# Entry of a chunked-attention and short-convolution kernel: last tile of the first block in halves, first weight casts on other engines, exponential table per head pair

## The diff under test

The fourth tile of block 0 is loaded as two 128x512 halves, each with its own statistics dependency, and normalised half by VectorE and half by ScalarE. The small table `cst` is declared after the x tiles. The first two weight casts may go to GpSimd or VectorE, no longer to ScalarE; the others stay as they were. `etab` is tracked as eight pieces, its zeroed corner set per head pair. In the scheduler the DMA time assumed for a transpose goes from `1.2 / DMA_MB` (3.87 us per MB) to `TR_MB` (7.6 us per MB). `FRAC0` equals `FRAC`, and `CHAIN` is False, so the `chain` branch does nothing.

```diff
+TR_MB = 7.6
...
-                dmaq = max(dmaq, s + 0.15) - n["mb"] * 1.2 / DMA_MB
+                dmaq = max(dmaq, s + 0.15) - n["mb"] * TR_MB
...
     load_tile(0, 0)
+    for t in range(1, TPB - 1):
+        load_tile(0, t)
+    for k in range(2):
+        P.dma("sp", lambda e, k=k: e.dma_start(
+            out=xs[:, TPB - 1, k * 512:(k + 1) * 512], in_=x_d[TPB - 1][:, k * 512:(k + 1) * 512]),
+            "xh%d" % k, writes=["xs%dh%d" % (TPB - 1, k)], mb=0.25)
+        P.nodes[-1]["chain"] = CHAIN
     P.dma("sp", lambda e: e.dma_start(out=cst[:], in_=cst_d), "cst", writes=["cst"], mb=0.02)
-    for t in range(1, TPB):
-        load_tile(0, t)
+    P.nodes[-1]["chain"] = CHAIN
...
-                reads=xn1 + ["nrc"], writes=["etab"], us=t_act(256, 1))
-        P.op("pool", lambda e: e.memset(etab[64:128, :, 0:64], 0.0), writes=["etab"], us=0.5)
+                reads=xn1 + ["nrc"], writes=["etab%d" % h], us=t_act(256, 1))
+            if h % 2:
+                P.op("pool", lambda e, h=h: e.memset(etab[64:128, h - 1:h + 1, 0:64], 0.0),
+                     writes=["etab%d" % (h - 1), "etab%d" % h], us=0.2)
...
-        P.any_op({"pool": (lambda e: e.tensor_copy(out=dst, in_=v), 1.25),
-                  "act": (lambda e: e.activation(out=dst, in_=v, func=AF.Copy), 1.05)}, reads=br, writes=[res])
+        copy = lambda e: e.tensor_copy(out=dst, in_=v)
+        P.any_op({"pool": (copy, 1.25), "dve": (copy, 1.2)} if nbuf[0] < 3 else {
+            "pool": (copy, 1.25), "act": (lambda e: e.activation(out=dst, in_=v, func=AF.Copy), 1.05)},
+            reads=br, writes=[res])
...
-             reads=["xs%d" % s], writes=["stats0_%d" % u], us=0.7)
+             reads=["xs%dh%d" % (s, k) if b == 0 and t == TPB - 1 else "xs%d" % s],
+             writes=["stats0_%d" % u], us=0.7)
...
+        if b == 0 and t == TPB - 1:
+            half = ["xs%d" % s, "xs%dh0" % s, "xs%dh1" % s]
+            P.op("dve", lambda e: e.tensor_scalar(
+                out=v[:, 0:512], in0=xs[:, s, 0:512], scalar1=mv0[:, u, 0:1], scalar2=rstd0[:, u:u + 1],
+                op0=ALU.subtract, op1=ALU.mult),
+                reads=half + ["mv0_%d" % u, "rstd0_%d" % u], writes=[vr + "a"], us=0.6)
+            P.op("act", lambda e: e.activation(out=v[:, 512:D], in_=xs[:, s, 512:D], func=AF.Identity,
+                                               bias=nmr0[:, t:t + 1], scale=rstd0[:, u:u + 1]),
+                 reads=half + ["nmr0_%d" % t, "rstd0_%d" % u], writes=[vr + "b"], us=t_act(512, 2))
+            return
...
-            reads=rs + ["etab"], writes=rs, us=t_dve(2 * n, 2.0) + 0.06)
+            reads=rs + ["etab%d" % (2 * pair), "etab%d" % (2 * pair + 1)], writes=rs, us=t_dve(2 * n, 2.0) + 0.06)
```

More of the change, by code:

```diff
@@ L35 @@
 FRAC = 0.5
+FRAC0 = 0.5
+CHAIN = False
 BEFORE = 14
@@ L129, in schedule @@
         succ = [[] for _ in nodes]
+        link = 1e9
         for k in range(len(nodes) - 1, -1, -1):
@@ L134, in schedule @@
             n["alap"] -= n.get("early", 0.0)
+            if n.get("chain"):
+                n["alap"] = min(n["alap"], link)
+                link = n["alap"] - n["mb"] / DMA_MB
             for d in n["deps"]:
@@ L458, in load_tile @@
         P.dma("sp", lambda e: e.dma_start(out=xs[:, s, :], in_=x_d[n]), "xl%d" % s, writes=["xs%d" % s])
+        if b == 0:
+            P.nodes[-1]["chain"] = CHAIN
     load_tile(0, 0)
+    for t in range(1, TPB - 1):
[5 more added lines that the diff above has]
+        P.nodes[-1]["chain"] = CHAIN
     P.dma("sp", lambda e: e.dma_start(out=cst[:], in_=cst_d), "cst", writes=["cst"], mb=0.02)
-    for t in range(1, TPB):
-        load_tile(0, t)
+    P.nodes[-1]["chain"] = CHAIN
     P.op("pool", lambda e: e.memset(ident[:], 0.0), writes=["ident"])
@@ L590, in second_affine @@
     def second_affine(kc):
[L591 to L594, removed]
+        v = xnT[:, 1, kc, :]
+        P.any_op({"dve": (lambda e: e.tensor_scalar(
+                      out=v, in0=v, scalar1=g0T[:, kc:kc + 1], scalar2=b0T[:, kc:kc + 1],
+                      op0=ALU.mult, op1=ALU.add), 0.4)},
+                 reads=["cst"] + ["xnT1_%d" % t for t in range(TPB)], writes=["xnT1k%d" % kc])
         P.nodes[-1]["early"] = 6.0 - 0.4 * kc
@@ L616, in ln0_res_a @@
         xr = ["xs%d" % s]
+        halves = ["xs%dh0" % s, "xs%dh1" % s] if b == 0 and t == TPB - 1 else []
         P.op("dve", lambda e: e.scalar_tensor_tensor(
@@ L619, in ln0_res_a @@
             op0=ALU.subtract, op1=ALU.mult),
-            reads=xr + ["mv0_%d" % u, "ag0"], writes=xr, us=1.28)
+            reads=xr + halves + ["mv0_%d" % u, "ag0"], writes=xr, us=1.28)
     def ln0_res_b(b, t):
@@ L644, in first_T @@
                     v[:, kc * 128:(kc + 1) * 128], ident[:]),
-                    reads=[vr, "ident"], writes=[tb[kc][1]], us=0.1)
+                    reads=[vr + ("" if t < TPB - 1 else "a" if kc < 4 else "b"), "ident"],
+                    writes=[tb[kc][1]], us=0.1)
             warm({1: 12, 2: 8}.get(t, 0))
@@ L691, in unit_q @@
     def unit_q(b, p):
+        assert b == 0 or scored[p] == (b - 1, 2 if (b - 1) % nbs else 1)
         assert b == 0 or all((b, t) in acts for t in range(TPB))
@@ L715, in unit_za @@
             out=gate[:, b % 2, t, :], in0=tz[:], scalar=1.0, in1=mm[i][:, :], op0=ALU.add, op1=ALU.mult),
-            reads=["tz", "mm%d" % i], writes=["gate%d_%d" % (b % 2, t)], us=0.69)
+            reads=["tz", "mm%d" % i], writes=["gate%d_%d" % (b % 2, t)] + (["gate1_3a", "gate1_3b"] if b == 1 and t >= 2 else []), us=0.69)
     tzb = [(tz[:], ["tz"]), (tz2[:], ["tz2"])]
@@ L981, in qk_batch @@
         bank = [2, 0, 1] if len(batch) == 3 else [0, 1]
+        for pair in {f[0] for f in batch}:
+            scored[pair] = (b, scored[pair][1] + 1 if scored.get(pair, (-1, 0))[0] == b else 1)
         for x, (pair, grp) in zip(bank, batch):
@@ L1018, in qk_batch @@
                     near_bias(pair, j)
+    scored = {}
     biased = {}
@@ L1198, in block @@
                 at(z, lambda two=mine[:2]: qk_batch(two, b))
-            z += FRAC * S
+            z += (FRAC if b else FRAC0) * S
             z = place(units, z, p * S + 8)
```

## The computation

```python
def reference(x, ln0_g, ln0_b, w_in, rel_bias, conv_w, conv_b, w_out, ln_g, ln_b):
    x = layer_norm(x, ln0_g, ln0_b)          # (32, 2048, 1024) float32
    for l in range(DEPTH):                   # DEPTH = 1
        h = mixer_layer(x, w_in[l], rel_bias[l], conv_w[l], conv_b[l], w_out[l])
        x = layer_norm(ALPHA * x + h, ln_g[l], ln_b[l])
    return x

def mixer_layer(x, w_in, rel_bias, conv_w, conv_b, w_out):
    proj = jnp.einsum('bsd,de->bse', x, w_in)                     # w_in 1024 x 4096
    q, k, v, z_a, bg, cg, h, z_c = jnp.split(proj, 8, axis=-1)    # 512 wide each
    y_att = chunk_attention(heads(q), heads(k), heads(v), rel_bias) * jax.nn.silu(z_a)
    y_conv = short_gated_conv(bg, cg, h, conv_w, conv_b) * jax.nn.silu(z_c)
    return jnp.einsum('bse,ed->bsd', jnp.concatenate([y_att, y_conv], -1), w_out)
```

## Where the time went without the edit

| what | value |
|---|---|
| time, median of 3 runs | 1301.56 us (1301.37 to 1301.79) |
| profiled execution | 1301.55 us, span 1299.9 us |
| TensorE, VectorE, ScalarE, GpSimd busy | 1267.5, 967.2, 743.3, 513.2 us |
| TensorE busy in 0 to 22 us | 9.33 us |
| TensorE busy in 60 to 80 us, mean granted clock | 15.85 us, 0.97 |
| the same in 80 to 100 us | 19.72 us, 0.86 |
| the same in 160 to 1260 us | 1099.69 us, 1.00 |
| DMA busy share in 22 to 26, 60 to 80, 160 to 1260 us | 1.01, 1.07, 0.27 |

### Profiler output for the unedited kernel

One profiled execution on the slowest core, in us unless ns is written; L12 is line 12 of the kernel. 1 busy time (PEld: TensorE's weight loads), 2 busy tenths in 40 slices (PEclk: granted clock), 3 DMA queues, 4 the chain that ended last, 5 costly groups with the idle time before them and its releaser, 6 DMA issues.

```text
span 1299.9 us, 27403 instructions; the slowest of 8 cores (1298.3 to 1299.9 us)
## 1 busy us (share of the span) xinstructions
PE 1267.5 (98%) x8316; PEld 597.5 (46%) x8316; DVE 967.2 (74%) x1772; ACT 743.3 (57%) x1091; POOL 513.2 (39%) x769
## 2 busy tenths in 40 slices
PE   6989999999999999999999999999999999999996
PEld 3434444444444444444444444444444444444443
DVE  2479976878777696776877777787777868868487
ACT  5765565665545565565654556565564565656562
POOL 2455442533334352443533434443344333424233
PEclk9989999999999999999999999999999999999998
DMA  9994323312233322223213223223223213232022
GB/s 289 321 241 123 88 72 86 90 42 74 74 83 91 90 63 53 83 75 87 82 37 87 78 78 90 60 72 67 82 81 90 68 48 85 74 86 58 10 74 74
DMA packets 126000, 117.15 MB, mean 90 GB/s; under 512 B 103200, under 2 KB 103200, under 8 KB 125728
## 3 DMA queue, kind: packets, MB, share of 16 engines
q1 hardware_dynamic: 125856, 115.40, 31.8%
HBM read 57.69 MB, written 33.55 MB: 70 GB/s over the span
## 4 chain that ended last, share of the span: by engine, by line
PE 94%; DMA 3%; POOL 1%; SPq 1%; ACT 1%; issue 1%; DVE 0%; POOLq 0%; DVEq 0%; ACTq 0%
PE mm L673 33%; PE sc L673 16%; PE mm L684 13%; PE mm L787 12%; PE sc L989 6%; PE sc L1045 5%; PE sc L684 4%; PE sc L787 4%; DMA xs<-w_in 3%; PE mm L856 0%; SPq L587 0%; POOL xs L956 0%; PE sc L856 0%; DMA xnT<-xhb 0%; ACT PT L1002 0%
## 5 line engine op out<-in xcount | busy, mean ns | idle before, releaser
L673 PE MATMUL mm<-xnT,w_in_sb 128*128 128x512 bf16 x2072 | 505.0, 380 | 5.7 <-POOL w_in_sb L511 4.0
L1002 ACT ACTIVATE PT<-sc 128x1024 bf16<-128x1024 f32 (+1 forms) x288 | 270.0, 1002 | 124.1 <-PE sc L989 123.1
L673 PEld LDWEIGHTS mm<-xnT,w_in_sb 128*128 128x128 bf16 x2072 | 195.6, 98 | 204.3 <-issue 19.3
L673 PE MATMUL sc<-xnT,w_in_sb 128*128 128x512 bf16 x1000 | 247.1, 379 | 0.0
L1045 PE MATMUL sc<-vA,PT 128*128 128x65 bf16 x2240 | 203.2, 193 | 1.9 <-DVE PT L1029 1.8
L1045 PEld LDWEIGHTS sc<-vA,PT 128*128 128x128 bf16 x2240 | 149.3, 97 | 109.3 <-issue 3.5
L1063 POOL TENSOR_TENSOR pvs<-pvs,rden 128x256 f32<-128x256 f32 x128 | 125.4, 980 | 161.3 <-DVE rden L1062 85.7
L1029 DVE TENSOR_TENSOR PT<-PT,etab 128x512 bf16<-128x512 bf16 (+1 forms) x304 | 119.8, 404 | 87.4 <-ACT PT L1002 83.3
L684 PE MATMUL mm<-w_in_sb,xnT 128*128 128x512 bf16 x768 | 183.9, 379 | 0.0
L787 PE MATMUL mm<-w_out_sb,yT 128*128 128x512 bf16 x720 | 174.2, 379 | 0.0
L673 PEld LDWEIGHTS sc<-xnT,w_in_sb 128*128 128x128 bf16 x1000 | 93.9, 98 | 102.5 <-issue 7.9
(11 more groups left out here) (120 smaller groups left out, 1487.3 us busy)
## 6 DMA issues: line engine op xcount, KB each, us to landing
xs<-x SPq DMA_DIRECT2D x64, 512.0 KB, 4.7
out<-xs SPq DMA_DIRECT2D x60, 512.0 KB, 3.1
xs<-w_in SPq DMA_DIRECT2D x20, 512.0 KB, 12.7
g1bc_sb<-w_in SPq DMA_DIRECT2D x4, 512.0 KB, 12.7
b1bc_sb<-w_in SPq DMA_DIRECT2D x4, 512.0 KB, 14.4
vA<-w_in SPq DMA_DIRECT2D x4, 512.0 KB, 14.0
yT<-ytok SPq DMA_TRANSPOSE x128, 2.3
out<-xs SPq DMA_DIRECT2D x8, 256.0 KB, 2.1
```

The source lines that it names most:

```text
L673: P.op("pe", lambda e, i=i, kc=kc: e.matmul(mm[i][:, :], lhsT=w_in_sb[:, kc, c0:c0 + 128], rhs=xnT[:, sl, kc, :], start=(kc == 0), stop=(k ...
L1002: P.op("act", lambda e, x=x, sp=sp, w=w: e.activation(out=PT[:, sp, :, 0:w], in_=sc[x][:, :, 0:w], func=AF.Exp, scale=0.125), reads=scr[x] ...
```

## On the chip

The edit hardly moved the run time (+0.20%).

| | before | after |
|---|---|---|
| median of all 16 runs | 1302.38 us (lowest 1301.36) | 1305.32 us (lowest 1303.28) |
| ratio after to before | | 1.0020, interval 1.0012 to 1.0028 |
| profiled execution, span of its slowest core | 1301.55, 1299.9 us | 1305.52, 1304.0 us |
| spans of the eight cores | 1298.3 to 1299.9 us | 1299.3 to 1304.0 us |

The change made the kernel slower by 0.2%. Five of the eight cores stayed within 0.7 us of the slowest span of before; cores 0, 2 and 6 (1304.0, 1302.3, 1300.9 us) are those that lie furthest out, and the slowest core is the time.

A forecast was written before the change was run, and what follows sets the result against it. The weight stream was taken to bound the first 100 us, TensorE the rest. A gain of 0 to 0.5 us at the start and near 3 us at the last input weight led to 1298.4 us, range 1294.8 to 1301.8.

The forecast's parts named there:

- Nothing of the change can pay between 160 and 1260 us, since TensorE idles 0.31 us there.: 160 to 1260 us: TensorE bounds the kernel and idles 0.31 us, so the change can gain nothing there.
- The start comes 2 us earlier and loses it again to the weight queue.: Kernel start: first projection 2 us before 18.43 us, then TensorE waits for a queued weight near 32.94 us; counted 0 to 0.5 us.
- The load of the last input weight moves, and half of a 5.7 us hole comes back.: Last input weight, issued at 71.11 us: reordered loads recover about half of a hole costing 5.7 us, near 3 us.
- The other side: Last input weight issued later still behind longer transposes: hole twice as long, about 1306 us; slower by over 0.2% had chance 0.06.

## Review

### Why the prediction was wrong

The kernel was forecast at 1298.4 us, faster, and came out 0.2% slower: 1305.32 us against 1302.38, ratio 1.0020 (1.0012 to 1.0028).

**The main cause.** Every core lost about 5 us between 150 and 1273 us, where TensorE had had next to no idle time, and 3.6 us of it is the cost of instruction fetches that now fall on transposes of x by DMA for which TensorE waits next. Instructions reach the engines by DMA packets, of 16 KB for TensorE and 8 KB for the others, and for ScalarE, VectorE and GpSimd the count of instructions sets when they come. Without such a packet beside it no transpose of x took over 3.39 us; with one, up to 4.90 us in the changed kernel. In each block of 512 tokens one pair of transposes has almost no time to spare, and five such pairs met a fetch (0.40, 0.70, 0.54, 1.56 and 0.40 us).

With waits that are already fulfilled put into ScalarE, VectorE and GpSimd alone, order unchanged, four of the five steps went away and the loss fell from 5.06 to 3.17 us; the fifth, which met a packet of TensorE's stream, stayed, and went away when TensorE's stream was shifted as well. With TensorE's stream shifted in the kernel before, the cores of one execution differed: three met a fetch at one pair and waited 1.2 to 1.4 us there, and five met it 1 us after the landing and did not wait.

The order of instructions has a part in it too. Most of these pairs had some 0.6 us to spare in the kernel before and none in the changed one, which by itself costs at most 0.2 us in a block but lets a delay of 0.4 to 0.6 us through. How much of the 3.6 us the old margins would have saved was not tried; for three of the five pairs, 1.34 us together, they were larger than the delay.

The Trainium skill, "DMA: Bandwidth & Descriptors", section "Queues, rings and completion order", counts refills among the traffic of a runtime-internal row of the DMA rings, row 14, and says that a DMA engine takes turns between rows a whole packet at a time. The trace agrees in part: the 8 KB packets are on queue 14, but TensorE's 16 KB packets are on queue 8, and the transpose that took 4.90 us was delayed by 1.7 us, more than the packet's own 0.92 us.

**"Nothing of the change can pay between 160 and 1260 us, since TensorE idles 0.31 us there."** This is the step that failed. That TensorE has no idle time to give says that nothing can be gained; it does not say that nothing can be lost. I read it as a stretch that a change of the first 100 us leaves alone, and put the loss at nothing, where 5.06 us was measured.

**"The start comes 2 us earlier and loses it again to the weight queue."** The second half held: the gate projections behind that weight began at 32.77 us instead of 32.94. The first was mis-sized: 0.38 us for 2 us between the slowest cores, and nothing in the median of the eight. VectorE took 1.41 us for half a tile, and ScalarE's half waited behind it, its scale being computed on VectorE after that half.

**"The load of the last input weight moves, and half of a 5.7 us hole comes back."** The mechanism was right in its origin and wrong in its place. TensorE waited 3.99 us for the last input weight in the core that I read, and I expected the new load order to give about 3 us of that back. The weight was still issued behind block 1's first two transposes, and the hole stayed at 1.7 to 3.6 us, 1.9 us in the median of the cores before and after. What the scheduler's new transpose time moved was the load of the second affine table, behind the second two transposes; that removed a wait for VectorE's affine of block 1, 1.6 to 4.3 us on seven of eight cores before and gone on all eight after, and gone too with the transpose time changed alone. With it went a stretch at a lower granted clock: from 80 to 90 us it was 0.73 to 0.83 on six cores before, and 0.72 and 0.87 on two after, 1.00 on the others. Work at 110 us was 2.9 us or more early on six cores; that this is near the 3 us that I forecast is luck, since another wait gave it.

**The slowest core.** In the median of the cores 3.5 us gained by 110 us and 5.06 us lost after it leave work 1.55 us later. The time is that of the slowest core, and in the profiled run the two slowest, 0 and 2, had little of the gain (0.1 and 1.6 us at 110 us). Their hole was 3.60 and 3.08 us, and after it eight matmuls took 3.57 and 3.41 us; where it was 2.03 us or less they took 1.89. Mean granted clock from 80 to 100 us, core 0 and then core 1:

```profile
80.00:100.00 20.00, 19.57 (x105) 8.50 (x108) 18.28 (x28) 14.46 (x22) 8.86 (x10) 0.86 0.81 242
...
80.00:100.00 20.00, 19.42 (x120) 8.40 (x119) 20.00 (x32) 15.20 (x23) 12.39 (x11) 1.00 0.89 273
```

(Columns: stretch, length, busy time of TensorE, its weight loads, VectorE, ScalarE, GpSimd, granted clock, DMA share, GB/s.) Core 0 spent part of that stretch at 1.2 GHz instead of 2.4. That the hole is what set the slowest cores apart is read from these traces and was not tried by itself. Its length alone does not decide: core 0 of the kernel before waited 3.06 us there and its eight matmuls took 1.89 us. Which core is the slowest changes from run to run.

**The other side**, that the last input weight comes later still and the hole doubles, to end at 1306 us, gave nearly the measured time by a mechanism that did not happen.

Open: the 0.86 us lost near 153 us, in part a wait of 0.77 us for ScalarE's `ubuf`, an input of the convolution (0.48 us with the waits in ScalarE, VectorE and GpSimd), and a few tenths in steps of up to 0.29 us that met no fetch; why TensorE's fetch near 1026 us moved at all, since its recorded instructions are 17,961 after and 17,958 before; why a packet of 0.92 us delays a transpose by 1.7; why the transpose time alone gave about 2 us at 110 us on three cores and the whole change 3.5; and what a schedule with no critical pair on any fetch would reach, which no run here had.

### What to carry to other kernels

A stretch where the critical engine never idles can only lose, and it can lose by a change elsewhere that merely alters the number of instructions ahead of it: before crediting or blaming a change of a few microseconds, look whether the DMAs that end waits met packets of kind "instruction". The kernel before held a lucky alignment, in which no such packet delayed a critical transfer past its margin; each of the six other programs here lost something after 150 us, on all cores or on some. More slack before the wait, by estimate some 2 us for the second transpose of a pair (5.47 us at worst against 3.39 without a fetch), would be a sturdier remedy, though it was not tried. Look at all cores, too: the slowest core's trace was the only one of eight that did not show the wait which the change removed.

### What was not expected of the hardware

- A single instruction packet, of a queue that takes 0.4% of the DMA time by the profile's page, can hold a 3.2 us transpose to 4.90 us; the worst in any of the seven kernels was 5.47 us, beside a 16 KB and an 8 KB packet.
- The fetches come at nearly the same place in the work on all eight cores, within 0.2 to 0.4 us in the median of the changed kernel's fetches, so there their cost is alike on each (losses of 4.6 to 5.4 us) and does not average out. In the kernel before with TensorE's stream shifted, a difference of some 3 us in the fetch's place decided which cores paid.
- A wait that is already fulfilled is not free: on ScalarE it took about 0.06 us, and on TensorE 0.106 us, so that 136 of them moved the first transpose from 11.23 to 16.05 us.
